# Probabilities times values by halves of 64 queries, with pairs of half-depth products over 64 keys, and a ring of three PSUM banks

### Which function is being tuned?

```python
W_BUF = min(WINDOW, PAST_LEN)          # WINDOW = BLOCK = 128
def attn_prompt(q, k, v, sink):
    ...
    kk, vv = with_prev(k), with_prev(v)
    s = jnp.einsum('bnqhgd,bnkhd->bnhgqk', qb, kk, preferred_element_type=jnp.float32) * SCALE
    qi = jnp.arange(BLOCK)[:, None]
    kj = jnp.arange(2 * BLOCK)[None, :]
    diff = BLOCK + qi - kj
    blk = jnp.arange(nb)[:, None, None]
    valid = (diff >= 0) & (diff < WINDOW) & (blk * BLOCK - BLOCK + kj >= 0)
    s = jnp.where(valid[None, :, None, None], s, NEG)
    p = sink_softmax(s, sink.astype(jnp.float32).reshape(1, 1, N_KV_HEADS, GROUP, 1, 1))
    o = jnp.einsum('bnhgqk,bnkhd->bnqhgd', p.astype(vv.dtype), vv)
    return o.reshape(b, s_len, ATTN_W)
```

### What was edited?

For a unit with two blocks of keys, the four matmuls of 512 columns (4 heads x 128 queries) become eight of 256 columns (4 heads x 64 queries). The late 64 queries take all 128 keys of their own block and only keys 64 to 127 of the block before; the early 64 queries take all 128 keys of the block before and only keys 0 to 63 of their own. The four products over 64 keys are issued alternately on the lower and the upper 64 rows of the array, early and late in turn. The early half's result lies in another bank than the late half's: bank 2 of `aux`, where the turned probabilities were. Those move to the ring's fourth bank, and the ring of the groups has three banks left. A unit of the first block keeps full depth, as four matmuls of 256 columns in place of two of 512. ScalarE's copy and VectorE's sum read the result from two banks. Two of the last transposes swap places, and one waits for one ring bank instead of two.

```diff
+    RB = 3
     def uses(bank, g):
-        return (g + 3 - bank) // 4
+        return (g + RB - 1 - bank) // RB
...
-        pT1 = aux[:, 2, :]
+        pT1 = ring[:, 3, :]
         pO = aux[:, 3, :]
+        o_halves = aux[:, 2:4, 0:2 * P]
...
-        Y_AT = (0, 3, 0, 3, 0, 1, 2, 0, 3)
+        Y_AT = (0, 3, 0, 3, 0, 1, 3, 0, 2)
...
-                out = ring[:, g % 4, 0:cs.stop - cs.start]
-                if g >= 4:
-                    pe.wait_ge(free[g % 4], g // 4)
+                out = ring[:, g % RB, 0:cs.stop - cs.start]
+                if g >= RB:
+                    pe.wait_ge(free[g % RB], g // RB)
...
             def pv(l, u):
                 pe.wait_ge(S["o_taken"], l * (2 * NB + 1) + 1 + u)
-                for which in range(1 if b == 0 else 2):
+                probs = [slice(4 * part, 4 * part + 4) for part in range(2)]
+                early, late = slice(0, P // 2), slice(P // 2, P)
+                o_early, o_late = (o_halves[:, i, :].rearrange("p (t n) -> p t n", t=4) for i in range(2))
+                if b == 0:
+                    pe.wait_ge(S["pl_done"], l * 2 * NB + u + 1)
                     for part in range(2):
-                        if b == 0:
-                            pe.wait_ge(S["pl_done"], l * 2 * NB + u + 1)
-                        else:
-                            pe.wait_ge(S["masked"], n + (3 if which else part + 1))
-                        mm = nc.tensor.matmul(pO, v_of(m, b - which, g),
-                                              pw[m][:, which, 4 * part:4 * part + 4, :].rearrange("p a n -> p (a n)"),
-                                              start=(which == 0 and part == 0), stop=(part == 1 and which == (b > 0)))
+                        for out, half in ((o_early, early), (o_late, late)):
+                            mm = nc.tensor.matmul(out, v_of(m, b, g), pw[m][:, 0, probs[part], half],
+                                                  start=(part == 0), stop=(part == 1))
+                    mm.then_inc(S["pv_done"], 1)
+                    return
+                for part in range(2):
+                    pe.wait_ge(S["masked"], n + part + 1)
+                    nc.tensor.matmul(o_late, v_of(m, b, g), pw[m][:, 0, probs[part], late],
+                                     start=(part == 0), stop=False)
+                pe.wait_ge(S["masked"], n + 3)
+                for part in range(2):
+                    nc.tensor.matmul(o_early, v_of(m, b - 1, g), pw[m][:, 1, probs[part], early],
+                                     start=(part == 0), stop=False)
+                for part in range(2):
+                    nc.tensor.matmul(o_early, v_of(m, b, g)[early], pw[m][early, 0, probs[part], early],
+                                     start=False, stop=(part == 1))
+                    mm = nc.tensor.matmul(o_late, v_of(m, b - 1, g)[late], pw[m][late, 1, probs[part], late],
+                                          start=False, stop=(part == 1))
                 mm.then_inc(S["pv_done"], 1)
...
-                        nc.scalar.activation(ot[own, :], pO[other, :], ACT.Copy).then_inc(S["o_shifted"], 1)
+                        nc.scalar.activation(ot[own, :].rearrange("p (a n) -> p a n", a=2), o_halves[other], ACT.Copy)\
+                          .then_inc(S["o_shifted"], 1)
...
-                    V.tensor_tensor(raw[m][own, :, b * P:(b + 1) * P], pO[own, :].rearrange("p (t n) -> p t n", t=4),
-                                    ot[own, :].rearrange("p (t n) -> p t n", t=4), ALU.add).then_inc(S["o_taken"], 1)
+                    both = "p (a t n) -> p a t n"
+                    V.tensor_tensor(raw[m][own, :, b * P:(b + 1) * P].rearrange("p t (a n) -> p a t n", a=2),
+                                    o_halves[own].rearrange("p a (t n) -> p a t n", t=4),
+                                    ot[own, :].rearrange(both, a=2, t=4), ALU.add).then_inc(S["o_taken"], 1)
```

More of the change, by code:

```diff
@@ L301, in hybrid_trunk @@
         names = """const_made g_in g_turned g_ready consts_in x_turned x_hi x_sq x_lo
-            loaded0 loaded1 w_scaled w_hi w_lo w_used group_done free0 free1 free2 free3
+            loaded0 loaded1 w_scaled w_hi w_lo w_used group_done free0 free1 free2
             ss_done mean_done root_done r_done r_ready r_turned r_rows r_out rb_done
@@ L312, in hybrid_trunk @@
         loaded = [S["loaded0"], S["loaded1"]]
-        free = [S[f"free{i}"] for i in range(4)]
+        free = [S[f"free{i}"] for i in range(RB)]
         y_ready = [S["y_ready0"], S["y_ready1"]]
@@ L615, in turn_y @@
                 elif Y_AT[b] in (1, 2):
-                    for i in (2 * Y_AT[b] - 2, 2 * Y_AT[b] - 1):
+                    for i in (0, 1) if Y_AT[b] == 1 else (2,):
                         pe.wait_ge(free[i], uses(i, DEPTH * GROUPS))
@@ L693, in _ @@
                             for g in range(g0 + 15, g0 + 18):
-                                pe.wait_ge(free[g % 4], uses(g % 4, g + 1))
+                                pe.wait_ge(free[g % RB], uses(g % RB, g + 1))
                             pe.wait_ge(S["kc_taken"], l + 1)
@@ L811, in bank @@
                 sc.wait_ge(group_done, g + 1)
-                return ring[:, g % 4, 0:n]
+                return ring[:, g % RB, 0:n]
             def high(dst, s, ready):
@@ L871, in _ @@
                     g = g0 + s
-                    freed = (free[g % 4], uses(g % 4, g + 1))
+                    freed = (free[g % RB], uses(g % RB, g + 1))
                     if c == 0 and w >= 1:
@@ L905, in _ @@
                         dst = kT[:, cols(c)] if kind == "k" else raw[m][:, j, cols(c)]
-                        nc.scalar.activation(dst, bank(g), ACT.Copy).then_inc(free[g % 4], 1)
+                        nc.scalar.activation(dst, bank(g), ACT.Copy).then_inc(free[g % RB], 1)
                     if s == R_TURN[min(l, 1)]:
@@ L936, in _ @@
                         for h in range(g - NCH, g):
-                            sc.wait_ge(free[h % 4], uses(h % 4, h + 1))
+                            sc.wait_ge(free[h % RB], uses(h % RB, h + 1))
                         src = kT[:] if i == 0 else raw[m][:, i - 1, :]
@@ L1026, in _ @@
                         h = g0 + 2 * s - 4 + (s > 2)
-                        sc.wait_ge(free[h % 4], uses(h % 4, h + 1))
-                    nc.scalar.activation(c_pair(l, gates_of, s, n), src, ACT.Sigmoid).then_inc(free[g % 4], 1)
+                        sc.wait_ge(free[h % RB], uses(h % RB, h + 1))
+                    nc.scalar.activation(c_pair(l, gates_of, s, n), src, ACT.Sigmoid).then_inc(free[g % RB], 1)
                     if l == DEPTH - 1 and s == B_SLOTS - 2:
@@ L1271, in _ @@
                     r = rb[:, cols(c)]
-                    fr = free[g % 4]
+                    fr = free[g % RB]
                     if kind == "v":
@@ L1298, in _ @@
                         for h in range(g0 + NCH * i, g0 + NCH * i + NCH):
-                            ve.wait_ge(free[h % 4], uses(h % 4, h + 1))
+                            ve.wait_ge(free[h % RB], uses(h % RB, h + 1))
                         link(V.tensor_tensor(x, x, cosT[:], ALU.mult))
@@ L1331, in _ @@
                     if kind == "hc":
-                        ve.wait_ge(fr, uses(g % 4, g + 1))
-                        ve.wait_ge(free[(g - NCH) % 4], uses((g - NCH) % 4, g - NCH + 1))
+                        ve.wait_ge(fr, uses(g % RB, g + 1))
+                        ve.wait_ge(free[(g - NCH) % RB], uses((g - NCH) % RB, g - NCH + 1))
                         n = min(CH, SEQ - c * CH)
@@ L1377, in _ @@
                     t = tmp[:, s % 2, :]
-                    V.tensor_tensor(t, bank(g), xa[:, 0, f, cols(c)].bitcast(F32), ALU.add).then_inc(free[g % 4], 1)
-                    ve.wait_ge(free[g % 4], uses(g % 4, g + 1))
+                    V.tensor_tensor(t, bank(g), xa[:, 0, f, cols(c)].bitcast(F32), ALU.add).then_inc(free[g % RB], 1)
+                    ve.wait_ge(free[g % RB], uses(g % RB, g + 1))
                     V.tensor_tensor(t, t, xa[:, 1, f, cols(c)].bitcast(F32), ALU.add).then_inc(S["sum_ready"], 1)
@@ L1406, in _ @@
                     src = bank(g, n)
-                    ve.wait_ge(free[gated % 4], uses(gated % 4, gated + 1))
-                    V.tensor_tensor(t, src, c_pair(l, gates_of, s, n), ALU.mult).then_inc(free[g % 4], 1)
-                    ve.wait_ge(free[g % 4], uses(g % 4, g + 1))
+                    ve.wait_ge(free[gated % RB], uses(gated % RB, gated + 1))
+                    V.tensor_tensor(t, src, c_pair(l, gates_of, s, n), ALU.mult).then_inc(free[g % RB], 1)
+                    ve.wait_ge(free[g % RB], uses(g % RB, g + 1))
                     if l < DEPTH - 1:
```

### Where does the old version spend its time?

How to read it: one execution, slowest core, us unless ns; L and a number is a source line. 1 busy time by engine, 2 the same in 40 slices (tenths; PEclk the granted TensorE clock), 3 DMA queues, 4 the chain that set the end, 5 groups by cost and what they waited for, 6 DMA issues and landing times.

```text
span 1142.5 us, 18780 instructions
## 1 busy us (share of the span) xinstructions
PE 1133.7 (99%) x7255; PEld 1120.1 (98%) x7255; DVE 674.0 (59%) x1233; ACT 495.7 (43%) x1126; POOL 501.0 (44%) x655
## 2 busy tenths in 40 slices
PE   8999999999999999999999999999999999999998
PEld 8999999999999999999999999999999999999998
DVE  3175878888844444555614476879786444444435
ACT  6312656666643222333322146575755322133335
POOL 4493456666652232222446344566666323222220
PEclk9999999999999999999999999999999999999999
DMA  8741111111112212111074211111111212211104
GB/s 240 197 111 38 37 38 37 38 38 38 38 38 77 60 47 62 48 46 43 20 199 116 58 38 38 38 38 38 37 38 38 68 51 57 65 46 47 46 1 153
DMA packets 126820, 71.53 MB, mean 63 GB/s; under 512 B 41224, under 2 KB 121960, under 8 KB 126700
## 3 DMA queue, kind: packets, MB, share of 16 engines
q1 hardware_dynamic: 124408, 63.70, 19.7%
q10 hardware_dynamic: 2324, 6.64, 2.5%
HBM read 60.18 MB, written 6.77 MB: 59 GB/s over the span
## 4 chain that ended last, share of the span: by engine, by line
PE 89%; DVE 6%; ACT 3%; issue 1%; DMA 1%; SPq 0%; DVEq 0%
PE ring L507 82%; PE aux L521 2%; PE aux L545 2%; PE aux L530 1%; DVE yc L1340 1%; DMA xnat<-in_x_prompt_dram 1%; DVE st L1205 1%; DVE kst L1236 1%; ACT ptcp L879 1%; DVE qst L1233 0%; DVE up L1336 0%; DVE comb L1203 0%; DVE raw L1253 0%; PE aux L594 0%; PE aux L619 0%
## 5 line engine op out<-in xcount | busy, mean ns | idle before, releaser
L507 PE MATMUL ring<-act,ws 128*128 128x352 f32 (+2 forms) x6048 | 1000.4, 323 | 0.0
L507 PEld LDWEIGHTS ring<-act,ws 128*128 128x128 f32 x6048 | 967.2, 188 | 3.4
L488 POOL TENSOR_TENSOR ws<-stage,ws 128x256 fp32r<-128x256 f32 x352 | 283.8, 838 | 495.7 <-ACT ws L808 494.9
L482 POOL TENSOR_TENSOR stage<-stage,gT 128x256 f32<-128x256 f32 x208 | 143.9, 721 | 31.8 <-DMA stage<-in_w_in_dram 31.8
L817 ACT ACTIVATE act<-tmp 128x352 fp32r<-128x352 f32 x120 | 59.6, 496 | 223.1 <-DVE tmp L1380 143.6
L808 ACT ACTIVATE ws<-stage 128x1024 fp32r<-128x1024 f32 (+1 forms) x83 | 90.5, 1090 | 40.9 <-PE ring L507 17.9
L1102 DVE TENSOR_TENSOR act<-tmp,act 128x352 fp32r<-128x352 f32 x120 | 74.7, 623 | 40.2 <-ACT act L817 40.0
L461 POOL TENSOR_SCALAR_AFFINE_SELECT pw<-pw 128x512 fp32r<-128x512 f32 x56 | 38.6, 692 | 74.4 <-ACT pw L967 67.4
L1378 DVE TENSOR_TENSOR tmp<-ring,act 128x352 f32<-128x352 f32 x48 | 25.2, 524 | 66.9 <-PE ring L507 66.9
L507 PE MATMUL ring<-pT,ws 128*128 128x352 f32 (+2 forms) x288 | 53.9, 322 | 0.0
L956 ACT ACTIVATE gate<-gate 128x352 f32<-128x352 f32 x48 | 23.8, 497 | 65.0 <-DVE gate L1285 40.3
(11 more groups left out here) (199 smaller groups left out, 1006.1 us busy)
## 6 DMA issues: line engine op xcount, KB each, us to landing
stage<-in_w_in_dram SPq DMA_DIRECT2D x36, 512.0 KB, 3.9
stage<-in_w_in_dram SPq DMA_DIRECT2D x32, 256.0 KB, 3.8
stage<-in_w_pg_dram SPq DMA_DIRECT2D x16, 512.0 KB, 3.8
rotq<-raw ACTq DMA_DIRECT2D x32, 132.0 KB, 2.4
xnat<-in_x_prompt_dram SPq DMA_DIRECT2D x8, 512.0 KB, 7.9
stage<-in_w_out_dram SPq DMA_DIRECT2D x32, 128.0 KB, 2.9
stage<-in_w_out_dram SPq DMA_DIRECT2D x16, 256.0 KB, 3.1
ptcp<-in_p_prompt_dram SPq DMA_DIRECT2D x4, 512.0 KB, 4.7
```

The lines of the kernel that those rows point to most:

```text
L482: scaled = nc.gpsimd.tensor_tensor(part, part, gT[:, l, k:k + 2].rearrange("p (k a) -> p k a", a=1) .to_broadcast([P, 2, P]), ALU.mult)
L488: rest = nc.gpsimd.tensor_tensor(ws[:, s, 1, k:k + 2, :], stage[:, s, k:k + 2, :], ws[:, s, 0, k:k + 2, :].bitcast(F32), ALU.subtract)
L507: mm = nc.tensor.matmul(out, ws[:, w % 2, wp, kw, :], x[:, xp, kx, cs], start=(i == 0 and wp == 0 and xp == 0), stop=(i == n - 1 and wp == 1))
```

### How long did it take before?

| what | value |
|---|---|
| time, median of 3 runs | 1144.07 us (1143.65 to 1144.09) |
| the profiled execution: its own time, its span | 1144.57 us, 1142.5 us |
| TensorE matmuls (PE) | 1133.7 us busy, 99%, 7255 instructions |
| TensorE weight loads (PEld) | 1120.1 us busy, 98%, 7255 instructions |
| VectorE (DVE), ScalarE (ACT), GpSimd (POOL) | 674.0, 495.7 and 501.0 us busy |
| granted TensorE clock | 0.9 or more of full speed in all 40 slices of the page, mean 1.0 |

### What was expected?

The prediction took TensorE, busy 99% of the span, to bound the kernel. It summed 1144.1 - 6 (shorter values products) + 2 (changes of depth) + 1 (VectorE's pace) = 1141 us, range 1138.6 to 1146.0 us.

### Did it help?

Change in run time: +0.42%.

| kernel | time, median | against the kernel before |
|---|---|---|
| before | 1144.12 us (1143.65 to 1144.79) | |
| changed | 1149.01 us (1148.69 to 1149.32) | ratio 1.0042, 95% interval 1.0029 to 1.0055 |

The change makes the kernel 4.9 us slower. The profiled execution of the changed kernel took 1148.85 us with a span of 1146.5 us (before: 1144.57 and 1142.5 us).

The account below looks back on a forecast made before the run.

Parts of the forecast that it names:

- this term: Values product, full-depth to half-depth products and back: some tens of ns a time, taken as 0.07 us a unit, 2 us.
- The step that pairs run side by side: Values product: two pairs on separate row halves and banks cost 238 ns if each pair runs side by side.
- the saving of 0.21 us a unit: Values product with two blocks of keys: 0.71 us in place of 0.93 us, 6 us less for 28 units.
- The step on VectorE: Attention, where VectorE sets the pace, shortly before a turn of probabilities: about 1 us of the gain goes.
- The step on the ring: Groups' banks: a ring of three should cost little, though a few waits may appear.
- The strongest way to slower: Values product: pairs one after another, one exposed weight load, 0.21 us more a unit, 1150 us; chance of slower 0.20.

### Why was the prediction wrong?

It forecast 1141 us, 3 us faster; the kernel took 1149.01 us, 4.9 us slower, outside the range of 1138.6 to 1146.0 us.

- The main cause: TensorE loses about 0.20 us when it goes from products over 128 keys (full depth) to products over 64 keys (half depth), and 0.20 us again on the way back, 0.40 us for each visit to half depth. A pair is two half-depth products, one on the lower and one on the upper 64 rows. By the chain of waits the first pair takes 0.31 us and the next 0.11, and the 12 matmuls of 352 columns behind them take 2.11 to 2.13 us instead of 1.91 to 1.93. In the 28 units of attention that have two blocks of keys, one visit each, that is 11 us, against 0.24 us a unit, 6.7 us, that the pairs save over four full products. The runs show it from both sides: with those products at full depth, all else as changed, the kernel took 1144.92 us; with the same products spread over two visits a unit, 1159.58 us.
- The step that failed was the size of this term. The prediction named it ("some tens of ns a time") and put it at 0.07 us a unit, 2 us in all; it measured about 0.40 us a unit. 0.48 us for the full products, 0.22 for the pairs and 0.40 for the two changes of depth make 1.10 us a unit in place of 0.92 to 0.93, about 0.18 us more.
- The step that pairs run side by side was right. The two of a pair start at the same 191.34 us, and with the upper ones left out the unit stayed as long and the kernel took 1147.65 us. The Trainium skill, page "TensorE: Matmul & The Clock Gate", Part 3 on packing small matmuls, says that tiles on different rows run concurrently; the trace agrees.
- The trace shows what the visit costs is made of, in part: at both changes of depth the weight load starts together with its matmul (191.33 and 191.34 us) instead of 0.11 to 0.16 us ahead of it. How much is this load of 0.18 us, no longer ahead, and how much is an array that first has to empty, no run separates. The Trainium skill, page "TensorEngine Tiling (Array Packing)", Key Properties, says that changing the tiling mode, not just the tile, drains TensorE; the 0.2 us at each change and none between the two pairs agree with that. They would agree with a load that cannot start early as well.
- A good part of the price could have been read before. The kernel before already has products over 64 rows, in the decode scores, once per key head and layer. Its chain of waits shows them (line 567 is a full-depth transpose, 568 the two products over 64 rows of 32 columns, 507 the groups' matmul):

```profile
118.55 0.26 PE aux L567
118.81 0.33 PE aux L568 x2
119.14 7.88 PE ring L507 x48
```

  The 48 matmuls behind them take 7.88 us, where 48 take 7.63 elsewhere: 0.25 us more. About 0.10 us of that is there without a change of depth, since 24 matmuls behind full-depth products of 32 columns take 3.92 us instead of 3.82 (at 100.87 us of the same chain). Two of those full-depth products take 0.21 us, the two over 64 rows 0.33. So an estimate from these rows is 0.12 and 0.15 us, 0.27 us a visit: less than the 0.40 us measured, but four times what was taken, and enough to turn the saving of 0.21 us a unit into a loss. The prediction had taken its price with an eye on the length of a weight load, 188 ns.
- The step on VectorE was right in kind and turned round in effect. It expected 1 us of gain to be lost where VectorE sets the pace. TensorE became slower instead, and about 0.8 us a layer of its longer products fell into waits that the kernel before had there: between the sixth and the eleventh unit the lag of the changed kernel behind the kernel before grows by 0.08 to 0.09 us, where five units elsewhere add 0.89. So 28 x 0.18 = 5.0 us became 3.4 us; with 0.6 us at the start this is the 4.0 us by which the profiled span grew. The medians differ by 4.9 us. Of the 0.9 us between, 0.6 us is that the profiled execution of the kernel before took 0.45 us more than its median and that of the changed kernel 0.16 us less; 0.3 us lies outside the spans. How long these waits are differs between profiles: with the ring of three alone, the values product as before, the stretch from the sixth to the eleventh unit took 57.8 us in both layers, against 58.3 us in the kernel before. Whether the moved banks or the one execution made that difference is not shown.
- The step on the ring was right: a ring of three costs nothing that these runs can tell. With the ring of three alone the kernel took 1143.85 us, ratio 1.0002 (0.9992 to 1.0011), and TensorE never waited for a bank of it.
- The strongest way to slower was named with 1150 us, near the measured time, but by luck: it had the pairs run one after another and one weight load exposed per unit. The pairs run together, and the loss comes at both changes of depth.

### What carries over to other kernels?

Count the changes between full-depth products (over 128 rows) and half-depth ones (over 64), not only the columns: here each visit to half depth costs 0.40 us, and each pair of 256 columns saves about 0.12 us, so by an estimate from these rows a visit needs four pairs or more of that width before it gains; two lose. Look in the trace for a place where the kernel already makes such a change, and read the runs of matmuls behind it, because half of the price is booked on them. A product that shares TensorE with long full-depth streams may be cheaper at full depth with zeros in it: with all eight at full depth the kernel took 1144.92 us (1.0011 of the kernel before), with four of them at half depth 1149.01 us (1.0042).

### What was not expected of the hardware?

- A change of depth costs the same 0.2 us whether one pair, two pairs or two single products stand in the visit (0.31 us for the first product or pair each time), and no record of a wait shows it: the page has TensorE 99% busy in both kernels.
- All six profiled executions begin with 18 transposes of a constant, from 2.19 us on, each about 0.21 us behind the one before it, and at some point the transposes go over to 0.11 us each, at a granted clock of 1.00 on both sides of that point. In the kernel before this came at 6.0 us, in the changed kernel and the one with two visits only at 8.4 to 8.5 us. There the first eight transposes of the input took 1.89 and 1.72 us, where the kernel before had eight in 1.09 us, and the attention began 0.57 and 0.35 us later (first scores at 137.96 and 137.73 us, before 137.38). So it differs between executions of the same instructions: with the half-depth products put to full depth, or with the upper ones left out, the instructions up to that point are those of the changed kernel, and the first eight took 1.09 and 1.10 us. What sets the point in an execution is open.
